# Output projection of a hybrid decoder step: 1056 tokens as 512, 512 and 32 moving columns instead of three times 352

**Profile.** The page is one execution under the profiler, slowest core; times in us unless marked ns, Lnnn a source line. Parts: engine busy times, 40 slices in busy tenths (PEclk is TensorE's granted clock), DMA queues, the critical chain, the costliest instruction groups (busy, mean ns, idle before and its releaser), DMA issues.

```text
span 3509.8 us, 43286 instructions
## 1 busy us (share of the span) xinstructions
PE 3183.1 (91%) x17774; PEld 2719.8 (77%) x17774; DVE 1737.7 (50%) x2152; ACT 769.1 (22%) x1149; POOL 837.3 (24%) x566
## 2 busy tenths in 40 slices
PE   6889998998768566799999999999999999999998
PEld 3674443575245455699999999999799999999998
DVE  2169988898886566333232323364233233232355
ACT  2221244233135322231111111142121011111131
POOL 1425333434500343011222112220011121122120
PEclk8889998998859877799999999999689999999999
DMA  2250110343600321211111111110011111111111
GB/s 84 80 170 31 58 57 22 120 126 116 183 1 1 96 63 51 84 37 49 49 49 38 48 49 49 44 66 33 26 36 37 49 49 37 49 49 37 49 49 56
DMA packets 140859, 208.47 MB, mean 59 GB/s; under 512 B 16111, under 2 KB 101591, under 8 KB 140653
## 3 DMA queue, kind: packets, MB, share of 16 engines
q1 hardware_dynamic: 125557, 155.07, 13.5%
q0 software_dynamic: 15104, 50.47, 4.8%
HBM read 182.97 MB, written 22.78 MB: 59 GB/s over the span
## 4 chain that ended last, share of the span: by engine, by line
PE 56%; DVE 2%; issue 1%; DVEq 0%; ACT 0%; DMA 0%; ACTq 0%
PE ps L1939 52%; PE ps L2383 1%; PE ps L2331 1%; PE ps L2386 1%; DVE square_total L1988 1%; DVE x_split L1974 0%; PE ps L1997 0%; DVE y_rows L2771 0%; DVE xT L2655 0%; PE ps L2025 0%; DMA w_raw<-in_w_out 0%; PE ps L2390 0%; PE ps L2388 0%; DVEq L1989 0%; ACT exact L1982 0%
## 5 line engine op out<-in xcount | busy, mean ns | idle before, releaser
L1939 PE MATMUL ps<-x_split,w_split 128*128 128x352 f32 x8064 | 1316.4, 325 | 24.9 <-issue 14.3
L1939 PEld LDWEIGHTS ps<-x_split,w_split 128*128 128x128 f32 x8064 | 1306.2, 190 | 29.2 <-issue 18.3
L2566 POOL TENSOR_TENSOR w_split<-w_raw,w_split 128x2048 fp32r<-128x2048 f32 x76 | 351.7, 4628 | 1569.3 <-ACT w_split L2437 1569.3
L1939 PE MATMUL ps<-hidden,w_split 128*128 128x352 f32 x3168 | 518.1, 324 | 4.3 <-DVE xT L2655 4.3
L1939 PEld LDWEIGHTS ps<-hidden,w_split 128*128 128x128 f32 x3168 | 514.9, 189 | 4.9 <-DVE xT L2655 4.9
L476 PE MATMUL ps<-w_chunk,hT 128*128 128x512 f32 (+3 forms) x1008 | 404.4, 555 | 27.0 <-DMA w_chunk<-in_w_in 27.0
L476 PEld LDWEIGHTS ps<-w_chunk,hT 128*128 128x128 f32 (+1 forms) x1008 | 170.8, 184 | 234.6 <-issue 202.4
L2655 DVE TENSOR_TENSOR xT<-xT,ps 128x1056 f32<-128x1056 f32 x176 | 220.8, 1254 | 232.9 <-PE ps L1939 229.4
L2437 ACT CAST w_split<-w_raw 128x2048 fp32r<-128x2048 f32 x78 | 148.4, 1903 | 846.7 <-PE ps L1939 843.5
L2632 DVE TENSOR_TENSOR silu<-ps,rstd 128x1056 f32<-128x1056 f32 x44 | 55.3, 1258 | 437.4 <-PE ps L1939 420.6
L2642 DVE TENSOR_TENSOR exact<-silu,ps 128x1056 f32<-128x1056 f32 x44 | 55.2, 1254 | 353.2 <-PE ps L1939 353.2
(11 more groups left out here) (315 smaller groups left out, 3396.0 us busy)
## 6 DMA issues: line engine op xcount, KB each, us to landing
w_raw<-in_w_up SPq DMA_DIRECT2D x44, 1024.0 KB, 5.1
w_raw<-in_w_down SPq DMA_DIRECT2D x22, 1024.0 KB, 4.9
w_chunk<-in_w_in SPq DMA_DIRECT2D x6, 2048.0 KB, 8.4
x_rows<-in_x_prompt SPq DMA_DIRECT2D x16, 512.0 KB, 5.5
w_raw<-in_w_ple_gate SPq DMA_DIRECT2D x8, 1024.0 KB, 5.1
w_gate_tile<-in_w_in SPq DMA_DIRECT2D x8, 512.0 KB, 4.2
w_raw<-in_w_out SPq DMA_DIRECT2D x4, 1024.0 KB, 6.4
out_y_prompt<-y_rows SPq DMA_DIRECT2D x8, 512.0 KB, 3.1
```

The source lines that it names most:

```text
L1939: m = pe.matmul(out, w[a], x[b][:, g * GC:(g + 1) * GC], start=first and i == 0, stop=last and i == 2)
L2566: pool.tensor_tensor(dst, raw[:, slot, 0:cols], high_part.bitcast(F32), ALU.subtract).then_inc(split_ready, 1)
```

**Starting point.**

| | before |
|---|---|
| median of three runs | 3505.96 us (3499.18 to 3507.56) |
| the profiled execution | 3511.59 us |
| its span, first to last instruction | 3509.8 us |
| mean granted TensorE clock | 0.928 of full |
| TensorE busy (matmul) | 3183.1 us, 91% |
| VectorE, ScalarE, GpSimd busy | 50%, 22%, 24% |
| output projection on TensorE | 1449.6 to about 1543.5 us |

**Computes.**

```python
def ab_mixer(h, pos, w_in, w_out, lb, glr_norm_w, s0, attend):
    ...
    att = attend(q, k, v, qi, ki, iw).reshape(B, T, A_Q)
    glr, s_new = glr_mix(bq, bf, bi, bg, lb, glr_norm_w, s0)
    y = jnp.concatenate([att, glr.astype(att.dtype)], axis=-1) @ w_out
    return y, k, v, ki, s_new
```

**Modification.** The output projection alone uses a new cut, WHOLE = ((0, 512), (512, 1024), (1024, 1056)): two groups that fill a bank and one of 32 columns. The number of matmul instructions stays 576: 384 of 512 columns and 192 of 32 in place of 576 of 352. Since the three banks are no longer filled alike, VectorE's addition becomes two instructions, 1024 columns of two banks and 32 of the third; the signal to TensorE and ScalarE is on the second. All other callers of `three_pass` give no columns and keep theirs.

```diff
+WHOLE = ((0, 512), (512, 1024), (1024, R))
-def three_pass(pe, out, w, x, g, first, last):
+def three_pass(pe, out, w, x, g, first, last, columns=None):
     for i, (a, b) in enumerate(((0, 0), (0, 1), (1, 0))):
-        m = pe.matmul(out, w[a], x[b][:, g * GC:(g + 1) * GC], start=first and i == 0, stop=last and i == 2)
+        start, end = columns or (g * GC, (g + 1) * GC)
+        m = pe.matmul(out, w[a], x[b][:, start:end], start=first and i == 0, stop=last and i == 2)
     return m
...
                     for g in range(G):
-                        m = three_pass(pe, ps[:, 3 * s + g, 0:GC], column_tiles(n // 2 % 2, s, d), [hs[:, a, d, :] for a in range(2)],
-                                       g, d == 0, d == KD - 1)
+                        m = three_pass(pe, ps[:, 3 * s + g, 0:WHOLE[g][1] - WHOLE[g][0]], column_tiles(n // 2 % 2, s, d),
+                                       [hs[:, a, d, :] for a in range(2)], g, d == 0, d == KD - 1, WHOLE[g])
...
             def add(n):
                 dve.wait_ge(o_done, n + 1)
-                x = grouped(xT[:, n, :])
-                dve.tensor_tensor(x, x, bank_cols(ps, 3 * (n % 2)), ALU.add).then_inc(o_added, 1)
+                b = 3 * (n % 2)
+                x = xT[:, n, 0:SEQ].rearrange("p (b n) -> p b n", b=2)
+                dve.tensor_tensor(x, x, ps[:, b:b + 2, :], ALU.add)
+                x = xT[:, n, SEQ:R]
+                dve.tensor_tensor(x, x, ps[:, b + 2, 0:NS], ALU.add).then_inc(o_added, 1)
```

**Predicted.** TensorE alone was taken to bound the projection; 6 x 226.7 + 333 = 1693 ns a step against 1440, times 64, adds 16.2 us to 3505.96, giving 3522.2 us, range 3513 to 3530 (the forecast's own 3518 to 3526).

**Effect.** Change in run time: +0.49%.

The changed kernel takes 3522.83 us (median of six runs, 3520.05 to 3525.44) against 3505.69 for the kernel before in the same comparison: 17.1 us slower, ratio 1.0049 with a 95% interval of 1.0036 to 1.0062. The forecast was 3522.2.

A forecast was written before the change was run, and what follows sets the result against it.

The forecast's parts named there:

- What bounds the stage: Output projection: TensorE alone carries the chain for 109.71 us, 675 matmuls, so each nanosecond per matmul counts in the whole.
- The price of 32 columns: Projection's short matmuls: three bare weight loads of 111 ns, 333 ns between long streams; bounds 31 to 222 ns each.
- a load of 0.11 us in fp32r: TensorE's weight loads: a 128 x 128 load takes 110 ns in fp32r, as in float32.
- one load ahead: TensorE's weight loads: loads run one ahead, not more, so three short matmuls cannot live on the long ones' slack.
- The price of 512 columns: Projection's long matmuls: 213.5 + 13.2 = 226.7 ns each, bounds 214.7 and 232.7 ns.
- The rival with 232.7 ns: Projection's long matmuls: the excess is per column, +18.5 us, 3524.5 us in all; chance 0.12.
- 0.4545 ns a column: Projection's matmul streams: the reading not taken, that the 160 ns of 352 columns scale with columns.
- a fixed 13.2 ns: Projection's matmuls: the reading taken, 13.2 ns as a price of each matmul at full clock, whatever its length.
- The rival with 214.7: Projection's long matmuls: the excess goes away with length, +11.6 us, 3517.6 us in all; chance 0.10.
- The sum: Projection: a step goes from 1440 to 1693 ns, 253 ns more; 64 steps make 16.2 us.
- The addition and the clock: Split addition on VectorE, 0.2 us later but covered, price nothing; the rest of the stage keeps full clock.
- the 3 us given: Allowance to both sides for half-clock dips that may come or go as everything later shifts by 16 us.

The follow-up runs named there:

- the two kernels with fewer instructions: The changed kernel without its short matmuls, 3493.51 us, and the changed kernel with two short matmuls a step in place of three, 3504.68 us.

**Why the prediction was right.**

**What bounds the stage.** TensorE alone, as argued from the earlier trace rows; the chain of waits after has no other engine in it, and with the addition split alone the time stayed.

**The price of 32 columns.** Forecast 333 ns for a run of three, measured 0.33 us between the long streams, and by taking the run out 333 ns a step. This is the mechanism of the forecast, and it holds. The two readings on which it stood, a load of 0.11 us in fp32r and one load ahead, were each tested by themselves: one load fewer took off 106 ns, two narrow ones 153 ns, and another order took off nothing.

**The price of 512 columns.** Forecast 226.7 ns; in every second step five of the six take 226 or 227, in the others all take 228 to 242, by the starts of the weight loads. Without the short ones a step is 1384 ns (11.07 / 8), 231 ns a matmul on average. The step came to 1717 in place of 1693 ns: 24 ns too many, 1.5 us over 64 steps, the first long matmul behind a run and every second step sharing them. This is the term that the forecast had too low, by 4 ns a matmul. The rival with 232.7 ns comes nearer to the step (1729, 12 ns off) and, by the other cut of 448 columns, to the round too, so that the number 3522.2 came out so close is in part luck; the interval of the medians holds both. Neither law is right as stated: streams of 226 ns can't be had from 0.4545 ns a column, and a fixed 13.2 ns does not give 242. The rival with 214.7 is out.

**The sum.** +16.2 forecast, +18.0 in the chain, +17.1 in the medians.

**The addition and the clock.** Nothing for both, as forecast. The stretch at half clock behind the norm products of layer 0, 3.4 us before, did not come in the profile after, where the 18 matmuls behind these products took 3.08 us in place of 4.63. Of the eleven kernels of the experiments only the one with the addition alone had it (4.64 us). So it comes and goes without the change, within the 3 us given.

The Trainium skill's rule for the gap ("TensorE: Matmul & The Clock Gate", "Back-to-back issue gap": N / 2.4 + 2.5 ns, about 25 ns for few columns) would by estimate have given +1.7 us. By the same section it is the gap of an isolated matmul and leaves the load out where columns are few. The trace agrees: the load of 128 columns, 0.11 us, is what a short matmul waits for here. A stream of 512 took 226 ns or more in place of the rule's 216.

**What to carry to other kernels.**

Where each matmul brings its own 128 x 128 weights, ask of every moving size whether its stream outlasts the next load: 256 columns did, 160 and 32 did not. A run of three short ones left three loads bare, a run of two left two, and long ones put between them changed nothing. Filling a bank is worth little by itself: with the short ones left out, a step of 1024 columns took 1384 ns, 1.35 ns a column, against 1440 for 1056, 1.36. The one cut tried whose uneven pieces all outlast a load (400, 400, 256) cost the same as three times 352. And where a loop shows a stop of one or two microseconds marked as issue soon behind its head, count the instructions to that stop and shift the loop past it.

**What the runs showed that was not expected.**

- The loop of layer 1's network lost 13 to 17 us in four jumps back by its place in TensorE's instructions: from norm products to norm products it took 791.0 us before and 791.3 after, 777.7 and 777.8 in the two kernels with fewer instructions, 773.8 and 774.1 in those with 20 more. Forty waits that cost nothing, 20 instructions, took the loss away. Eight instructions kept it, with longer stops.
- The unevenness of fp32r streams: the same 512 columns took 227 ns in one step and up to 242 in the next, and with the operand moved by 128 bytes all steps were slow, 1720 ns or more. Its cause is open.
- A 32-column addition from PSUM took 180 ns, against 243 for the nearest row before.
